# Transposes before scores in the steps of the prompt attentions

## The diff under test

In TensorE's loop, each step issues the transposes of the step behind before the scores of the step two ahead, where it had them the other way round. The lists of the other engines, the waits of each part, and the buffers are as they were.

```diff
             for m in range(M + 1):
                 s, i = m // 4, m % 4
+                if m >= 1:
+                    turn(m - 1)
                 if m + 2 < M:
                     scores(m + 2)
-                if m >= 1:
-                    turn(m - 1)
                 if m >= 5:
```

## The program it belongs to

```python
def masked_softmax(s, mask):
    s = jnp.where(mask, s, NEG)
    p = jnp.where(mask, jnp.exp(s - jnp.max(s, axis=-1, keepdims=True)), 0.0)
    return p / jnp.maximum(jnp.sum(p, axis=-1, keepdims=True), 1e-30)
...
    # layer 0 (nsa): o = g0 * o_cmp + g1 * o_slc + g2 * o_win, the last two being
    s = jnp.einsum('btkgd,btkmd->btkgm', qr, ks).astype(jnp.float32) * scale
    p = masked_softmax(s, smask[:, :, :, None, :])
    o_slc = jnp.einsum('btkgm,btkmd->btkgd', p.astype(vs.dtype), vs)
...
    # layer 1 (dsa), over the chosen keys
    s = jnp.einsum('btkgd,btmkd->btkgm', q, k).astype(jnp.float32) * HEAD_DIM ** -0.5
    p = masked_softmax(s, valid[:, :, None, None, :])
    return jnp.einsum('btkgm,btmkd->btkgd', p.astype(v.dtype), v)
```

## Where the time went without the edit

| what | us |
|---|---|
| median of three runs | 2309.28 (2305.55 to 2310.26) |
| the profiled execution's own time | 2303.72 |
| its span | 2301.9 |
| TensorE matmuls busy in the span | 2228.0 (97%) |
| VectorE busy | 1070.8 (47%) |
| ScalarE busy | 767.9 (33%) |
| GpSimd busy | 326.4 (14%) |
| scores of the first attention, first and last start | 595.0 and 732.2 |
| scores of the second attention, first and last start | 1752.5 and 1820.3 |

### Profiler output for the unedited kernel

How to read it: one execution, slowest core, us unless ns; L and a number is a source line. 1 busy time by engine, 2 the same in 40 slices (tenths; PEclk the granted TensorE clock), 3 DMA queues, 4 the chain that set the end, 5 groups by cost and what they waited for, 6 DMA issues and landing times. The chain is left out here.

```text
span 2301.9 us, 42625 instructions
## 1 busy us (share of the span) xinstructions
PE 2228.0 (97%) x17060; PEld 2019.7 (88%) x17060; DVE 1070.8 (47%) x1897; ACT 767.9 (33%) x1253; POOL 326.4 (14%) x411
## 2 busy tenths in 40 slices
PE   8999999999899899999999999999998889999999
PEld 8999999778544799999999999999665489999998
DVE  5433444444676554334444433443575744433442
ACT  4221222353565332212223222222355533222222
POOL 0000003102354110000030000003273320000002
PEclk9999999999999999999999999999999989999999
DMA  4332332434500223323323332332213022332332
GB/s 131 91 103 80 91 102 72 126 106 152 201 1 18 66 82 91 103 80 91 100 74 92 91 101 82 91 103 71 70 55 104 1 73 82 91 99 84 91 100 75
DMA packets 328218, 202.56 MB, mean 88 GB/s; under 512 B 11667, under 2 KB 308043, under 8 KB 328059
## 3 DMA queue, kind: packets, MB, share of 16 engines
q1 hardware_dynamic: 328122, 201.29, 29.6%
HBM read 194.74 MB, written 10.70 MB: 89 GB/s over the span
## 5 line engine op out<-in xcount | busy, mean ns | idle before, releaser
L161 DVE TENSOR_TENSOR w_lo<-w_stage,w_hi 128x1024 fp32r<-128x1024 f32 (+1 forms) x268 | 358.7, 1338 | 820.7 <-ACT w_hi L154 820.5
L154 ACT ACTIVATE w_hi<-w_stage 128x1024 fp32r<-128x1024 f32 (+1 forms) x278 | 314.1, 1130 | 734.7 <-PE y_ps L168 338.4
L166 PE MATMUL gate_ps<-h_hi,w_hi 128*128 128x260 f32 x1408 | 399.7, 284 | 11.4 <-DVE gate_t L680 4.9
L167 PE MATMUL gate_ps<-h_lo,w_hi 128*128 128x260 f32 x1408 | 398.4, 283 | 0.0
L166 PE MATMUL y_ps<-a_hi,w_hi 128*128 128x260 f32 x1408 | 398.0, 283 | 0.0
L166 PE MATMUL up_ps<-h_hi,w_hi 128*128 128x260 f32 x1408 | 398.0, 283 | 0.0
L168 PE MATMUL gate_ps<-h_hi,w_lo 128*128 128x260 f32 x1408 | 397.8, 283 | 0.0
L167 PE MATMUL up_ps<-h_lo,w_hi 128*128 128x260 f32 x1408 | 397.6, 282 | 0.0
L167 PE MATMUL y_ps<-a_lo,w_hi 128*128 128x260 f32 x1408 | 397.5, 282 | 0.0
L168 PE MATMUL y_ps<-a_hi,w_lo 128*128 128x260 f32 x1408 | 397.5, 282 | 0.0
L168 PE MATMUL up_ps<-h_hi,w_lo 128*128 128x260 f32 x1408 | 396.9, 282 | 0.0
(11 more groups left out here) (451 smaller groups left out, 3089.1 us busy)
## 6 DMA issues: line engine op xcount, KB each, us to landing
w_stage<-w_ffn_in SPq DMA_DIRECT2D x176, 512.0 KB, 3.7
w_stage<-w_ffn_out SPq DMA_DIRECT2D x64, 704.0 KB, 4.4
w_stage<-w_nsa_in SPq DMA_DIRECT2D x20, 512.0 KB, 3.5
w_stage<-w_dsa_in SPq DMA_DIRECT2D x16, 512.0 KB, 3.6
nsa_cmp_pages<-cache_nsa_cmp SPq DMA_DIRECT2D x16, 256.0 KB, 3.5
w_stage<-w_nsa_out SPq DMA_DIRECT2D x8, 512.0 KB, 3.6
w_stage<-w_dsa_out SPq DMA_DIRECT2D x8, 512.0 KB, 3.5
nsa_win_s<-state_nsa_win SPq DMA_DIRECT2D x1, 4080.0 KB
```

What stands on the lines that cost most here:

```text
L154: act.activation(e.w_hi[slot][:, 0:cols], e.w_stage[slot][:, 0:cols], ACT.Copy).then_inc(e.hi_done, 1)
L161: dve.tensor_tensor(e.w_lo[slot][:, 0:cols], e.w_stage[slot][:, 0:cols], e.w_hi[slot][:, 0:cols].bitcast(F32), ALU.subtract).then_inc(e.lo ...
L166: pe.matmul(out, w_hi, x_hi, start=first, stop=False)
L167: pe.matmul(out, w_hi, x_lo, start=False, stop=False)
```

## Timing with the edit

The kernel now needs 3.3% more time.

| what | before | changed |
|---|---|---|
| median, us | 2307.52 (2305.55 to 2310.26) | 2381.68 (2380.83 to 2382.75) |
| ratio to before | | 1.0332, 95% interval 1.0312 to 1.0353 |
| span of the profiled execution, us | 2301.9 | 2381.0 |
| TensorE matmuls busy, us | 2228.0 (97%) | 2252.1 (95%) |
| mean granted clock of TensorE | 0.99 | 0.979 |

The changed kernel is 74.2 us slower. The two attentions grew by 47.7 and 27.8 us in the traces, 75.5 us together, so the time went where the change is. The spans of these two executions differ by 79.1 us; the parts before, between and after the attentions' scores hold the remaining 3.6 us, none of them more than 2.7.

A forecast was written before the change was run, and what follows sets the result against it. The prediction took TensorE to bound both prompt attentions, with unchanged work. About 3 us more in each of 24 periods makes 72 us, so 2309 + 72 = 2381 us, between 2345 and 2405 us.

The forecast's parts named there:

- the two-block tile: In each four-step period, its transposes were to wait some 0.5 us for GpSimd's scaling.
- TensorE as the bound, and no slack behind it: In both attentions TensorE, busy 93.8 of 95 and 42.5 of 48 us, sets the time; nothing downstream absorbs a delay.
- The terms of a period: Idle times before the transposes of each four-step period, less today's idle: about 3 us more per period, 24 periods.
- The one-block tile: Before its transposes, a 1.8 us chain of reduction, copy and hand-offs, 0.6 us covered by values: 1.2 us idle.
- the four-block tile: Before its transposes, the same chain of VectorE's reduction, copy and hand-offs was to leave 0.5 us idle.
- The three-block tile: Its transposes were to wait about 1 us for ScalarE's copy, which stands behind exponentials of late scores.
- today's period: Four steps of the first attention before the change: about 8.7 us, from 63 steps between 595.0 and 732.2 us.
- The way to the other side: Transposes fill the 22.9 us that scores' weight loads waited for reductions: about 30 us less, 2280 us; chance of faster 0.04.

## Review

### Why the prediction was right

The forecast was 2381 us, with the way into it: TensorE bounds both attentions, its work stays the same, and new waits before the transposes lengthen each period of four steps by about 3 us, 24 times, 72 us in all. Measured were 2381.68 us, 74.2 us above the kernel before. In a period the tiles have one to four blocks of keys, and each tile's probabilities are transposed by TensorE into a PSUM bank that VectorE (for the two-block tile ScalarE) then empties.

**The main cause** is a tie between two in-order lists. With the transposes ahead, the scores of a step come late; VectorE's list has the reduction of those scores ahead of the copy that empties the transposes' PSUM bank, so the copy stands idle with its input ready, and TensorE waits to transpose again. In the trace of the first attention its transposes stood 24.1 us waiting for VectorE's copies, of 47.7 us that this attention had grown; before, none of them did. An experiment shows the cause: with only VectorE's copy moved ahead of the reduction, and TensorE's order still changed, the kernel took 2327.45 us instead of 2384.47 us on the same chip, where the kernel before took 2301.64 us: 57 of 83 us given back. With ScalarE's copy moved too it took 2314.12 us, 70 of 83. With ScalarE's alone, on another chip, it took 2370.27 us, 1.0284 of the kernel before there, where the changed kernel's ratios were 1.0332 and 1.0350. In the old order of TensorE the same two moves made no difference (1.0007), so they are no gain of their own. The Trainium skill, PSUM — Partial Sum Buffer, section Engine vs sequencer instructions, says that the queues of ScalarE, VectorE and GpSimd are strictly first in, first out and that matmuls start and complete in program order; the trace agrees for VectorE: a copy started more than 1.8 us after its transposes had ended (662.24 against about 660.4), though the engine stood idle until 661.28 with only the reduction ahead of it.

**TensorE as the bound, and no slack behind it:** right for the first attention, where it had been busy 93.8 of 95 us. In the second it had been busy 42.5 of 48 us, its matmuls already waiting here and there for GpSimd's scaling (7.6 us in the whole attention), so there the bound was looser than the forecast says. The lengthening of the two, 47.7 and 27.8 us, reached the end in full.

**The terms of a period,** read from one period of the first attention. The one-block tile was to wait 1.2 us and waited 1.17; the four-block tile 0.5 and waited 0.34; the two-block tile, for GpSimd's scaling, 0.5 and waited 0.46. The three-block tile was to wait about 1 us for ScalarE's copy and waited 0.63: 0.16 us for GpSimd and 0.47 us for ScalarE. That makes 2.6 us where the terms add up to 3.2. In every second period, which has four more matmuls for the values, the two-block tile did not wait and the three-block tile waited 0.97 us, half of it for GpSimd: 2.5 us. So the terms of the two-, three- and four-block tiles were together too large, and the term of the one-block tile was right. At the whole clock the periods of the first attention are 11.40 and about 12.2 us in turn, against 8.73 and about 9.5 before, so 2.67 us more and not 3; 16 of them make 43 us. (The forecast's 8.7 us for today's period is a mean that the quick first steps pull down; it is not in the sum.) In the second attention the periods with the small selection operations went from about 9.9 to 13.2 us (3.3 more), and the others from about 9.5 to 12.2; 8 of them make about 24 us. These operations stand ahead of the copies as well, which fits the longer waits for the copies, 1.48 and 0.72 us in place of 1.17 and 0.34; no run moved them alone. The sum of the waits is thus about 67 us.

**What the forecast left out is the clock.** With the idle time TensorE's granted clock fell, to 0.57 in the mean from 610 to 620 us, where it had been 1.00 before. Keeping TensorE busy with small filler matmuls in its idle time brought that stretch back to 1.00 and the kernel from 2384.47 to 2375.43 us, though the intervals of the two ratios overlap; in the traces it is about 7 us. So the close hit of the total owes something to luck: about 5 us too much in the waits and about 7 us missing for the clock all but cancel.

**The way to the other side** was that weight loads of the scores stood 22.9 us waiting for the reductions, and that transposes put there would win this back. In the changed kernel that wait is 2.3 us, so it did go, and nothing came of it. Weight loads run beside the matmuls ahead of them: in the 95 us with 93.78 us of matmuls, 44.42 us of weight loads had their place too. In the whole first attention of the kernel before, the scores' matmuls themselves had waited for a reduction once, 0.2 us, so the idle time of the weight loads had cost almost nothing.

### What to carry to other kernels

When two blocks of one engine's list change places, walk the lists of the engines that feed on them too: each should take things up in the order in which they become ready. A copy that only frees a buffer is as urgent as the work that waits for the buffer, and behind an operation whose input is late it delays both. If such an order has to change, change it in all lists together; here that gave back 70 of 83 us, though the old order of all lists was still the fastest, or equal with the copies first in it.

### What the runs showed of the hardware

That a reordering on TensorE lowers its clock was not expected. Between 598 and 612 us of the changed kernel the idle times before its matmuls were 0.94, 1.62 and 1.35 us at the longest, it was busy 6.17 of the 10 us from 600 on, and the granted clock was 0.75 in these and 0.57 in the next 10 us. These are means over stretches in which both of its levels, 1.2 and 2.4 GHz, occur. The 512-wide scores, from their start to the next instruction's, then took 2.0 us (615.17 to 617.18) instead of 1.1. Later in the same attention, from 630 to 710 us, waits of up to 1.17 us recur, TensorE was busy 63.12 of the 80 us, and the clock stayed at 1.00; from 720 to 730, among the same waits, it was 0.83. What tells these stretches apart was not found.

A lowered clock did not always cost time. In the second attention four matmuls of the values took 1.83 us in place of 1.08 (1852.67 us of the changed kernel, where the mean clock was 0.83), and the wait of 1.35 us for GpSimd that had followed them in the period before was gone. That period took 13.33 us, and the same period with fillers, at a whole clock, 13.33 us as well: the slower matmuls filled a wait.

The Trainium skill, TensorE: Matmul & The Clock Gate, Part 1, says that "the default state is throttled, and activity releases the throttle". By that rule matmuls put into the idle time should keep the clock up; the run with fillers agrees for the first attention, with 1.00 where there had been 0.57.
